# Order of the first transfers, a feature-major x, zeros on TensorE ahead of the first weights, and the steps of two norms placed elsewhere

## The diff under test

The gains and the other vectors come as one array of columns in a single transfer, laid out on the host; before, twenty small transfers brought them as rows, which TensorE turned. x comes a second time, feature-major (`x_t`), in four chunks that alternate with the four halves of the first unit's weights; the constants come after the second unit's first weights, and the token-major x (`h`) after the fourth unit's. X1 is made straight from the feature-major x. TensorE runs eight matmuls on zeros while it waits. The first norm's squares are taken from the feature-major x, added up on VectorE over several halves, summed over partitions by TensorE, and the root and reciprocal are taken as a row; two transposes give the column form. At the first feed-forward units the squares, the root and the row stand some halves later, the first unit's evacuation two halves later, and the order of transposes, splits and projections in proj1 is another.

```diff
@@ -342,10 +346,29 @@
             for u, c in enumerate((0, 1024, 2048, 6144)):
                 unit(s, 2 * u, w_in, c + i * COL)
+        def x_chunk(c):
+            sp.dma_start(G[:, 4 * c:4 * c + 4, :], a["x_t"][:, c * 1024:c * 1024 + 1024].rearrange("p (k t) -> p k t", k=4)).then_inc(x_landed[c], 16)
+
+        def first_unit_half(n, landed):
+            sp.dma_start(raw[:, n // 2, HALF * (n % 2):HALF * (n % 2) + HALF, :],
+                         w_in[n * 512:n * 512 + 512, 0:COL].rearrange("(k p) c -> p k c", p=P)).then_inc(landed, 16)
+
+        sp.dma_start(cols[:, :], a["columns"]).then_inc(cols_landed, 16)
+        x_chunk(0)
+        first_unit_half(0, first_half_landed[0])
+        x_chunk(1)
+        first_unit_half(1, raw_landed[0])
+        x_chunk(2)
+        first_unit_half(2, first_half_landed[1])
+        x_chunk(3)
+        first_unit_half(3, raw_landed[1])
+        s = At("moba")
+        load(s, 2, w_in[0:1024, 1024:1024 + COL])
         sp.dma_start(con[:, :], a["constants"]).then_inc(const_landed, 16)
-        for c in range(4):
-            sp.dma_start(h[:, :, c * 512:c * 512 + 512], a["x"][0][:, c * 512:c * 512 + 512].rearrange("(a p) d -> p a d", p=P)).then_inc(x_landed[c], 16)
-        moba(0)
+        load(s, 3, w_in[1024:2048, 1024:1024 + COL])
+        unit(s, 4, w_in, 2048)
+        unit(s, 6, w_in, 6144)
+        sp.dma_start(h[:, :, :], a["x"][0].rearrange("(a p) d -> p a d", p=P)).then_inc(h_landed, 16)
         loop(sp, Chain(None), 4, 0, moba, start=1)
...
-        for k, n in enumerate(vectors1):
-            pool.dma_start(vec_rows[16 * k:16 * k + 16, 0, :], a[n][0].rearrange("(k c) -> k c", c=P)).then_inc(vec_landed if k else gain_landed, 16)
-        for n in vectors2:
-            r0, nr = col[n] - P, a[n].shape[-1] // P
...
...
+        pool.wait_ge(rope_done, 1)
         for j in range(2):
             gain_row(j, "g_mix_post")
...
         act.wait_ge(eps_ready, 1)
-        act.wait_ge(vec_turned, 1)
-        A(cols[:, 0:16], pw[:, 3, 0:16], ACT.Copy).then_inc(vec_copied, 1)
+        A(small[:, 62:63], eps_col, ACT.Sqrt)
+        act.wait_ge(cols_landed, 16)
         for c in range(4):
-            gained_hi(0, c, "g_mix_pre")
+            act.wait_ge(x_landed[c], 16)
+            for kt in range(4 * c, 4 * c + 4):
+                ins = A(X1[:, kt, 0, :], G[:, kt, :], ACT.Copy, scale=vec("g_mix_pre", kt))
+                if kt % 2:
+                    ins.then_inc(x1_hi, 1)
             if c < LEAD:
                 hi(At("moba"), c - LEAD)
         def set_up_steps(m):
-            if m in (0, 1):
+            if m < 2:
                 for c in (2 * m, 2 * m + 1):
-                    square_h(0, c)
-            if m == 2:
-                root(0)
-            if m == 3:
-                row(0, 0, mix_rn)
-            if m == 6:
-                act.wait_ge(vec_turned, 2)
-                A(cols[:, 16:P + n_rows2], pw[:, 0, 16:P + n_rows2], ACT.Copy).then_inc(vec_copied, 1)
-                A(cols[:, P + 32:], pw[:, 1, 0:4 * FFT2], ACT.Copy).then_inc(vec_copied, 1)
+                    A(x_squares[c], G[:, 4 * c:4 * c + 4, :], ACT.Square).then_inc(x_squared, 1)
+            if m == 5:
+
+                act.wait_ge(sums_done, 1)
+                A(rn[:, 0, :], pw[:, 0, 0:TOK], ACT.Sqrt, bias=eps_col, scale=1.0 / DM).then_inc(root_done, 1)
             if m == 8:
                 act.wait_ge(lam_summed, 1)
...
         gained_hi(2, 0, "g_mlp_pre")
+        proj_unit(s, 2, 0)
         hi(s, 2)
-        proj_unit(s, 2, 0)
-        square_h(2, 0)
+        proj_unit(s, 3, 0)
         gained_hi(2, 1, "g_mlp_pre")
-        proj_unit(s, 3, 0)
         hi(s, 3)
-        square_h(2, 1)
         gained_hi(2, 2, "g_mlp_pre")
-        square_h(2, 2)
...
                     if first and isinstance(i, int):
                         if m == 0:
+                            square_h(2, 0)
+                            square_h(2, 1)
+                        if m == 1:
                             gained_hi(2, 3, "g_mlp_pre")
+                        if m == 2:
+                            square_h(2, 2)
                             square_h(2, 3)
-                        if m == 1:
+                        if m == 3:
                             root(2)
-                        if m == 3:
+                        if m == 4:
                             row(1, 0, rn[:, 1, :])
-                    if m % 4 == 3:
-                        u = m // 4
+                    if m in ((5, 7) if first and isinstance(i, int) else (3, 7)):
+                        u = m // 6
...
         nc.vector.memset(eps_col, EPS).then_inc(eps_ready, 1)
+        nc.vector.memset(junk[:, :], 0.0).then_inc(zeros_ready, 1)
+        dve.wait_ge(cols_landed, 16)
         for c in range(4):
-            gained_lo(0, c, "g_mix_pre")
+            for kt in range(4 * c, 4 * c + 4):
+                if kt % 2 == 0:
+                    dve.wait_ge(x1_hi, kt // 2 + 1)
...
             if c < LEAD:
                 lo(At("moba"), c - LEAD)
         def set_up_steps(m):
-            if m == 7:
-                dve.wait_ge(vec_copied, 3)
+            if m == 6:
                 c = col["lambda_q1"]
                 steps.step(TT(small[:, 20:21], cols[:, c:c + 1], cols[:, c + 1:c + 2], ALU.mult))
...
+            if m in (1, 2):
+
+                dve.wait_ge(x_squared, 2 * m)
+                steps.step(TT(x_squares[2 * m - 2], x_squares[2 * m - 2], x_squares[2 * m - 1], ALU.add))
             if m == 2:
-                norm_sum(0)
+                settled()
+                steps.step(TT(x_squares[0], x_squares[0], x_squares[2], ALU.add))
             if m == 3:
-                norm_inverse(0)
-                norm_diagonal(0)
-            if m == 4:
+                settled()
+                TT(x_squares[0][:, 0:2], x_squares[0][:, 0:2], x_squares[0][:, 2:4], ALU.add).then_inc(x_sum_ready, 1)
+            if m == 5:
+
+                dve.wait_ge(root_done, 1)
+                nc.vector.reciprocal(mix_rn, rn[:, 0, :]).then_inc(row_ready, 1)
                 dve.wait_ge(row_ready, 1)
+                dve.wait_ge(const_landed, 16)
+            if m == 8:
+
+                dve.wait_ge(col_turned, 1)
+                nc.vector.tensor_copy(norm_col[:, 0, :], pw[:, 0, 0:TOK].rearrange("p (q t) -> p q t", q=2)[:, :, 0]).then_inc(norm_done, 1)
+                dve.wait_ge(norm_done, 1)
...
         norm_inverse(1)
         dve.wait_ge(evac_done, U0["out1"] + 4)
+        dve.wait_ge(h_landed, 16)
         s = At("proj1")
         add_normed(1, 0, of_G(0))
+        lo(s, 0)
         add_normed(1, 1, of_G(1))
-        lo(s, 0)
-        add_normed(1, 2, of_G(2))
         gained_lo(2, 0, "g_mlp_pre")
         lo(s, 1)
+        add_normed(1, 2, of_G(2))
+        gained_lo(2, 1, "g_mlp_pre")
+        lo(s, 2)
         add_normed(1, 3, of_G(3))
-        lo(s, 2)
-        gained_lo(2, 1, "g_mlp_pre")
+        gained_lo(2, 2, "g_mlp_pre")
         lo(s, 3)
-        gained_lo(2, 2, "g_mlp_pre")
...
                     if first and isinstance(i, int):
-                        if m == 0:
+                        if m == 1:
                             gained_lo(2, 3, "g_mlp_pre")
-                        if m == 1:
+                        if m == 3:
                             norm_sum(2)
-                        if m == 2:
                             norm_inverse(2)
                             norm_diagonal(2)
-                        if m == 3:
+                        if m == 5:
                             dve.wait_ge(row_ready, 2)
-                    if m % 4 == 3:
-                        u = m // 4
+                    if m in ((5, 7) if first and isinstance(i, int) else (3, 7)):
+                        u = m // 6
...
-        pe.wait_ge(const_landed, 16)
-        pe.wait_ge(gain_landed, 16)
-        T(pw[:, 3, 0:16], vec_rows[0:16, 0, :], ident[0:16, 0:16]).then_inc(vec_turned, 1)
-        pe.wait_ge(vec_copied, 1)
-        for c in range(4):
-            pe.wait_ge(x_landed[c], 16)
-            turn(0, c)
+        pe.wait_ge(zeros_ready, 1)
+        for _ in range(8):
+            MM(pw[:, 3, :], junk[:, 0:P], junk[:, :], start=True, stop=True)
         def set_up_steps(m):
-            if m == 4:
-                norm_row(0, 0)
+            if m == 5:
+
+                pe.wait_ge(const_landed, 16)
+                pe.wait_ge(x_sum_ready, 1)
+                MM(pw[:, 0, 0:TOK], ones, x_squares[0][:, 0, :], start=True, stop=False)
+                MM(pw[:, 0, 0:TOK], ones, x_squares[0][:, 1, :], start=False, stop=True).then_inc(sums_done, 1)
             if m == 7:
                 pe.wait_ge(row_ready, 1)
-                pe.wait_ge(vec_landed, 16 * 20)
-                T(pw[:, 0, 0:P], vec_rows[:, 0, :], ident)
-                T(pw[:, 0, P:P + n_rows2], vec_rows[0:n_rows2, 1, :], ident[0:n_rows2, 0:n_rows2])
-                T(pw[:, 1, 0:2 * FFT2], vec_rows[0:2 * FFT2, 2, :], ident[0:2 * FFT2, 0:2 * FFT2])
```

(105 more changed lines are left out.)

## What the kernel has to compute

```python
def rmsnorm(x, g):
    y = xf * lax.rsqrt(jnp.mean(xf * xf, axis=-1, keepdims=True) + NORM_EPS)
    return y * g

u = rmsnorm(h, g_mix_pre[i])              # h is x at the start
proj = u @ w_in[i]
qa, ka, va, qb, kb, vb, ga, gb = jnp.split(proj, split_points, axis=-1)
...                                       # two attentions, gated: mixed
h = h + rmsnorm(mixed @ w_out[i], g_mix_post[i])
u2 = rmsnorm(h, g_mlp_pre[i])
ff = jnp.square(jax.nn.relu(u2 @ w_up[i])) @ w_down[i]
h = h + rmsnorm(ff, g_mlp_post[i])
...                                       # a gated embedding, then the second block
```

## Baseline

| | us |
|---|---|
| device time, median of 3 | 2828.84 (2828.77 to 2831.46) |
| the profiled execution's own time | 2826.97 |
| its span | 2825.2 |
| TensorE matmuls busy | 2778.4 (98%) |
| VectorE busy | 1788.9 (63%) |
| ScalarE busy | 1385.5 (49%) |

### One profiled run, no edit

How to read it: one execution, slowest core, us unless ns; L and a number is a source line. 1 busy time by engine, 2 the same in 40 slices (tenths; PEclk the granted TensorE clock), 3 DMA queues, 4 the chain that set the end, 5 groups by cost and what they waited for, 6 DMA issues and landing times.

```text
span 2825.2 us, 39765 instructions
## 1 busy us (share of the span) xinstructions
PE 2778.4 (98%) x14621; PEld 2372.9 (84%) x14621; DVE 1788.9 (63%) x2102; ACT 1385.5 (49%) x1764; POOL 43.6 (2%) x75
## 2 busy tenths in 40 slices
PE   7999999999999999999999999999999999999999
PEld 6888888888888888888787888878888888888887
DVE  5676766665655656556566566775677467657655
ACT  5555554446444434444466455554544344434453
POOL 1000000000000000000000000000000000000000
PEclk9999999999999999999999999999999999999999
DMA  7555546565555655556555455445555555555653
GB/s 231 179 178 164 178 161 197 182 199 178 186 198 182 203 190 183 195 183 207 193 179 174 147 164 179 150 142 186 179 186 198 196 182 190 193 193 178 225 188 138
DMA packets 413434, 517.78 MB, mean 183 GB/s; under 512 B 8810, under 2 KB 320384, under 8 KB 413088
## 3 DMA queue, kind: packets, MB, share of 16 engines
q1 hardware_dynamic: 410448, 508.39, 54.8%
q0 software_dynamic: 2896, 8.17, 1.0%
HBM read 512.34 MB, written 4.19 MB: 183 GB/s over the span
## 4 chain that ended last, share of the span: by engine, by line
PE 92%; DVE 3%; ACT 3%; issue 1%; DMA 0%; SPq 0%; ACTq 0%; DVEq 0%
PE ps L1781 37%; PE ps L1783 19%; PE ps L1791 11%; PE ps L1793 11%; PE ps L1792 11%; DVE E L1602 1%; ACT split L533 1%; DVE split L1070 1%; PE pw L1880 1%; ACT junk L564 1%; PE pw L1823 1%; DMA raw<-in_w_in 0%; ACT X L575 0%; PE pw L1881 0%; PE pw L1875 0%
## 5 line engine op out<-in xcount | busy, mean ns | idle before, releaser
L1070 DVE TENSOR_TENSOR split<-raw,split 128x1024 fp32r<-128x1024 f32 x960 | 1155.0, 1223 | 707.5 <-ACT split L533 702.5
L533 ACT ACTIVATE split<-raw 128x1024 fp32r<-128x1024 f32 x960 | 1003.0, 1056 | 821.9 <-PE ps L1793 452.2
L1781 PE MATMUL ps<-X,split 128*128 128x512 f32 x4352 | 1377.4, 398 | 2.9 <-DVE X L1102 1.4
L1783 PEld LDWEIGHTS ps<-X,split 128*128 128x128 f32 x4352 | 819.2, 188 | 193.8
L1783 PE MATMUL ps<-X,split 128*128 128x256 f32 x4352 | 856.6, 278 | 0.0
L1781 PEld LDWEIGHTS ps<-X,split 128*128 128x128 f32 x4352 | 666.9, 189 | 6.2 <-DVE X L1102 1.9
L1791 PE MATMUL ps<-split,X 128*128 128x512 f32 x1408 | 550.4, 391 | 2.8 <-ACT E L742 1.2
L1793 PE MATMUL ps<-split,X 128*128 128x512 f32 x1408 | 548.2, 389 | 0.0
L1792 PE MATMUL ps<-split,X 128*128 128x512 f32 x1408 | 548.1, 389 | 0.0
L1791 PEld LDWEIGHTS ps<-split,X 128*128 128x128 f32 x1408 | 264.6, 188 | 58.3 <-ACT E L742 2.4
L1793 PEld LDWEIGHTS ps<-split,X 128*128 128x128 f32 x1408 | 264.5, 188 | 54.9
(11 more groups left out here) (235 smaller groups left out, 1111.2 us busy)
## 6 DMA issues: line engine op xcount, KB each, us to landing
raw<-in_w_up SPq DMA_DIRECT2D x152, 1024.0 KB, 5.5
raw<-in_w_in SPq DMA_DIRECT2D x136, 1024.0 KB, 5.2
raw<-in_w_down SPq DMA_DIRECT2D x108, 1024.0 KB, 5.2
raw<-in_w_out SPq DMA_DIRECT2D x32, 1024.0 KB, 5.1
raw<-in_w_ple_gate SPq DMA_DIRECT2D x32, 1024.0 KB, 5.1
raw<-in_w_br_moba SPq DMA_DIRECT2D x8, 1024.0 KB, 5.4
raw<-in_w_br_diff SPq DMA_DIRECT2D x8, 1024.0 KB, 5.3
raw<-in_w_ple_proj SPq DMA_DIRECT2D x4, 1024.0 KB, 5.1
```

The lines of the kernel that those rows point to most:

```text
L533: A(split[:, k % RING, :, 0, :], raw[:, (k // 2) % RING, HALF * (k % 2):HALF * (k % 2) + HALF, :], ACT.Copy).then_inc(hi_done, 1)
L1070: TT(split[:, k % RING, :, 1, :], raw[:, (k // 2) % RING, HALF * (k % 2):HALF * (k % 2) + HALF, :], split[:, k % RING, :, 0, :], ALU.subtr ...
L1781: MM(ps[:, 2 * s + j, :], stay[:, 0, j * P:j * P + P], move, start=start, stop=False, skip_group_check=True)
L1783: ins = MM(ps[:, 2 * s + j, 0:TOK], stay[:, 1, j * P:j * P + P], move[:, 0, :], start=False, stop=stop, skip_group_check=True)
```

## Timing with the edit

Change in run time: -0.41%.

| | before | after |
|---|---|---|
| device time, median | 2828.77 us (2827.11 to 2831.46, 5 runs) | 2816.33 us (2814.20 to 2819.21, 5 runs) |
| ratio | | 0.9959, 95% interval 0.9948 to 0.9969 |
| the profiled execution's own time | 2826.97 us | 2819.21 us |
| its span | 2825.2 us | 2817.1 us |

The change makes the kernel 12.4 us faster by the medians.

The account below looks back on a forecast made before the run. The prediction took the kernel's start to be bound by delivery, then by TensorE's first-unit waits. About 9 us from the start and about zero from the feed-forward gave 2828.8 - 9.3, so 2819.5 us, range 2815.5 to 2823.5.

Parts of the forecast that it names:

- an earlier start: Kernel start: columns, x and weight halves queued in pieces end the fourth half near 21 us, a gain of 11 to 13 us.
- the wait for the norm's sum: Before the sixth half: TensorE waits for the squares' sum near 28.6 us, starts near 29.5 against 38.7, leaving about 9 us.
- the feed-forward's first units: First feed-forward: the later row removes part of the 2.3 us diagonal wait, the fourth half waits instead; about zero, within 2 us.
- The first matmul and the first halves: First unit's projection: copies, split and remainder put the first matmul near 9 to 10 us, the fourth half's end near 21.
- The landing: First weight transfer: 1.2 MB at 350 GB/s after about 2 us of start-up, first half there near 6 us.
- the landing of the seventh half's weights: Ahead of the squares' sum: 7.3 MB needed, landing near 23 to 24 us; landing late was part of the way to 2831.
- The clock behind the wait: After the sum's wait: possibly another short stretch at the lower clock; low in both places with late weights, 2831 us.

## Looking back

### Why the prediction was right, and where its sum was not

The prediction said 2819.5 us, 9.3 us less than before, in a range of 2815.5 to 2823.5; 2816.33 was measured, 12.4 us less. Its mechanism was right in the main: an earlier start, of which the wait for the norm's sum takes part back, and about nothing from the feed-forward's first units. That sum explains 8.5 us of the two traces. The other 4 us of the medians it did not foresee, and that they left the time inside the range, 0.8 us from its end, is luck.

**Main cause.** The gain that the traces show comes from the start: at the sum for the attention's norm, near 680 us, the changed kernel is 7.65 us ahead. The larger part is that the operand is made from a feature-major x, without transposes. These rows of the kernel before show what that removes (L1823 is the transposes, L575 and L1102 copy out of PSUM):

```profile
9.00 0.18 ACT L581 ACTIVATE cols<-pw 128x16 f32<-128x16 f32 x1
...
16.09 1.55 ACT L575 ACTIVATE X<-pw,cols 128x256 fp32r<-128x256 f32 x4
...
17.35 1.65 DVE L1102 SCALAR_TENSOR_TENSOR X<-pw,cols,X 128x256 fp32r<-128x256 f32 x4
...
19.15 1.94 PE L1823 MATMUL pw<-con,h 128*128 128x128 f32 x8 [4.73 <-DVE X L1102]
```

The last eight transposes wait 4.73 us for PSUM to be emptied, and that copying stands behind the split of the first weights at 15.12 in ScalarE's order; so the first projection matmul ran at 20.75. With the feature-major x but the constants and all of x ahead of the weights again, it ran at 15.66, the kernel was 5.15 us ahead at the norm's sum and took 0.9969 of the time before. With the new order alone, and x transposed as before, it ran at 20.63 and the time was the same (0.9997, interval 0.9988 to 1.0007). Once the transposes no longer stand ahead of the first weights, the order is worth 2.5 us more at the norm's sum (3.7 against another execution with the changed kernel's start). The prediction counted both together and did not say that one of them is worth nothing by itself. The gains as columns in one transfer and the other way to the norm came with the feature-major x in every kernel that has it and were not tested apart; before, the gains stood in columns at 9.2 us, so they are not what the last transposes waited for.

**The first matmul and the first halves.** Foreseen: first weights near 6 us, first matmul at 9 to 10, the fourth half (weights come in halves of 0.5 MB, four to a unit) done near 21, by 350 GB/s. Measured: weights on hand and split at 8.12, the first matmul at 10.58, the fifth half begun at 22.00. The landing is the step that was too short, by 2 us: the first weights and all that stands ahead of them are 1.2 MB, but at 172 GB/s in the first 5 us and 347 in the next 5, about 1.9 MB had come by 8.1 us (an estimate from these two windows), so transfers queued behind seem to have had a share in the delivery. Two other executions with this start had the first weights split at 7.33 and 7.52 us. In 15 to 30 us the rate was 358 GB/s. The Trainium skill, "DMA: Bandwidth & Descriptors", section "Where 436 GB/s comes from", puts the limit of transfers between HBM and SBUF at about 358 GB/s for one core. Here that is no ceiling: the changed kernel's window of 35 to 40 us reads 405 GB/s, and the measurement decides.

**The wait for the sum of squares.** Foreseen: the sum near 28.6 us, the sixth half near 29.5, 9 us ahead of before. Measured: the last addition ends at 28.81, the wait is 4.0 us, the sixth half starts at 29.73. The reason was only half right, and that the time came out is in part luck. The prediction let the landing of the seventh half's weights set the time; they were split by 25.67, while VectorE was busy with two additions until 27.08 and took the remainder behind them. With TensorE asking for the sum one half later, the wait was 0.44 us and the sum for the attention's norm came 3.72 us earlier (2.54 against another execution with the changed kernel's start): the wait and the slow stretch behind it took that much of what the start could give.

**The clock behind the wait.** The prediction named it as possible and put no price on it. After the 4.0 us of waiting the granted clock was 0.69 in 30 to 35 us, which is a stretch at 1.2 instead of 2.4 GHz. The lead is 9.2 us at the sixth half (29.73 against 38.89 before) and 7.65 us at the sum for the attention's norm; the 1.5 us between them are the price of that stretch. From the sixth half to that sum it takes 645.7 us with the stretch, and 644.2 in the kernel before, 644.0 with the old order of transfers and 644.0 without the zeros, which have none there. The eight matmuls on zeros did not prevent it. They did raise the clock for the first half: without them TensorE did 18 matmuls in 10 to 15 us and 30 in the next 5 us. But the wait for the sum took up that loss (2.16 instead of 4.0 us), and without the zeros the sum for the attention's norm came 2.55 us earlier, of which 1.6 are the missing slow stretch; the other 0.9 stood already at the sixth half, with the first weights 0.8 us earlier.

**The feed-forward's first units.** Foreseen: about zero, within 2 us, with the wait for the diagonal partly replaced by one for x's last chunk. Measured: the 2.3 us wait gone, a wait of 1.5 us for that chunk's remainder in its place, 0.86 us gained from the sum for the attention's norm to the second unit's squared ReLU: 41.00 us in the changed kernel, 41.86 before, and 41.89 in the changed kernel with this part put back. The gain can be larger: two more traces with the old steps (the kernel before with four matmuls added, and with the new order of transfers alone) took 43.46 and 43.33 us, as the granted clock was 0.83 in 710 to 720 us behind that 2.3 us wait; the three other traces with the new steps took 41.01 or 41.02.

**The term that was missing.** These parts make 8.5 us, and the medians differ by 12.4; the profiled executions lie 1.8 us below the median before and 2.9 above it after. The traces of the changed kernel and of the one without zeros show where such a difference can lie: the same stretch with the mLSTM's gates (the second block's start), windows of the changed kernel first, then of the kernel without zeros (length, busy time of PE, PEld, DVE, ACT and POOL with counts, granted clock, DMA share, GB/s).

```profile
1556.00:1564.00 8.00, 8.00 (x29) 6.37 (x28) 1.13 (x1) 3.00 (x3) 0.00 (x0) 0.68 0.63 209
1564.00:1572.00 8.00, 8.00 (x29) 6.39 (x29) 1.41 (x5) 3.42 (x3) 0.90 (x2) 0.71 0.00 0
```

```profile
1554.00:1562.00 8.00, 8.00 (x40) 6.30 (x38) 2.44 (x4) 3.55 (x4) 0.00 (x0) 1.00 0.38 121
1562.00:1570.00 8.00, 8.00 (x47) 7.06 (x47) 3.04 (x3) 5.33 (x6) 2.16 (x4) 1.00 0.29 87
```

In one execution the granted clock is 0.68 and 0.71 there, in the other 1.00. From the sum for the norm after the embedding to the end, the changed kernel's profiled execution took 1417.4 us and the other 1411.3; over 1500 to 1600 us their granted clocks are 0.95 and 1.00, which is about 5 of these 6.1 us (an estimate). The kernel before reads 0.95 there too. The changed kernel's five executions show a granted clock of 0.995, 0.995, 0.997, 0.997 and 0.996 for 2819.2, 2818.3, 2814.2, 2815.6 and 2816.3 us: the faster ones have the higher clock. So the rest of the 12.4 us goes with such stretches, as far as mean clocks show it, as none of the faster executions left a trace: the changed kernel has them in some executions more than in others. The kernel before had 0.993 to 0.995 in all 32 executions that were measured beside the experiments (2826.8 to 2830.3 us). Why the new start leaves them out at times is not settled: the kernel before with four matmuls added ahead of these stages kept 0.994 or 0.995 in all executions and gained nothing, so a later moment alone is not it. The Trainium skill, "TensorE: Matmul & The Clock Gate", section "What's actually happening", says that the clock follows how busy the array has been lately and that this watch does not start anew with the kernel. Executions that differ with the same program agree with that (2810.1 to 2810.6 us at 0.998 and 2817.5 to 2818.0 at 0.995 to 0.996 without the zeros); why the kernel before never reached such a clock is open, and no run here shows it.

### What to carry to other kernels

An earlier first transfer is worth what the first instruction in the consumer's program order can make of it: look which instructions stand ahead of it in that engine's order, and for whose data they wait, before transfers are reordered. When a start is pulled forward, follow the next value that all have to wait for (here the norm's sum), and place its consumer as late as its first use allows. Warming TensorE helped here only up to the next long wait. And a change of a few microseconds is better read at marks early in the two traces than from medians, into which later clock stretches go; but look at two executions with the same start first, as here they were 1.2 us apart at the first mark.

### What the runs showed of the hardware that was not expected

The granted clock that the profile shows cannot be relied on in the first microseconds: in the kernel without zeros it reads 1.00 in 10 to 15 us, while the count of matmuls (18 against 30 in the next 5 us) shows the array at a lower pace. Behind the same 2.3 us wait the granted clock stayed at 1.00 in two traces and fell in two others, which cost about 1.5 us. And the same late stretch of two programs that differ only at the start ran at a granted clock of 0.68 to 0.71 or at 1.00; executions of one program were up to 8 us of 2815 apart, the faster ones at the higher mean clock, which is more than the order of the transfers (2.5 to 3.7 us) or the feed-forward steps (0.86 us) are worth.
